# PEER experts: the up and down weights of two keys stored side by side and loaded by one transfer

**Profiler page.** One profiled execution on the slowest core, in us unless ns is written; L12 is line 12 of the kernel. 1 busy time (PEld: TensorE's weight loads), 2 busy tenths in 40 slices (PEclk: granted clock), 3 DMA queues, 4 the chain that ended last, 5 costly groups with the idle time before them and its releaser, 6 DMA issues. The chain is left out here.

```text
span 2817.0 us, 36989 instructions
## 1 busy us (share of the span) xinstructions
PE 2619.3 (93%) x12984; PEld 2186.8 (78%) x12984; DVE 2125.7 (75%) x3809; ACT 1343.8 (48%) x2125; POOL 902.0 (32%) x737
## 2 busy tenths in 40 slices
PE   4899979999999999999999989997898799999995
PEld 3656768888877899999989867866687688888884
DVE  4657658989687888888888866447434799999985
ACT  3224552547533333333333344444333588878884
POOL 2300024776433565655555521002000311122221
PEclk8999989999999999999999999999999799999998
DMA  7730011546799999999999962222212899999994
GB/s 240 265 123 1 31 62 61 164 128 254 291 332 324 363 367 369 364 355 354 348 350 354 334 216 91 90 85 70 90 62 71 291 402 380 369 371 368 367 359 175
DMA packets 281205, 682.53 MB, mean 242 GB/s; under 512 B 57940, under 2 KB 116052, under 8 KB 277848
## 3 DMA queue, kind: packets, MB, share of 16 engines
q1 hardware_dynamic: 221928, 481.31, 47.8%
q0 software_dynamic: 55664, 176.23, 17.5%
q10 hardware_dynamic: 3456, 23.07, 2.0%
HBM read 649.80 MB, written 55.84 MB: 250 GB/s over the span
## 5 line engine op out<-in xcount | busy, mean ns | idle before, releaser
L3498 ACT ACTIVATE ex_w_hi<-expert_raw 128x1024 fp32r<-128x1024 f32 x384 | 375.7, 1073 | 44.3 <-DMA expert_raw<-in_w 21.2
L2143 POOL DMA_INDIRECT got_rows<-in_u_rows,diff x160 | 244.3, 1527 | 219.6 <-DVE got_rows L2237 182.2
L2168 PE MATMUL bank<-v_hi,peer_w_hi 128*128 128x512 f32 x768 | 300.9, 392 | 8.9 <-DVE peer_w_lo L2271 8.8
L3547 DVE TENSOR_TENSOR ex_w_lo<-expert_raw,ex_w_hi 128x1024 fp32r<-128x1024 f32 x256 | 296.1, 1217 | 8.7 <-ACT ex_w_hi L3498 7.3
L2168 PE MATMUL bank<-v_lo,peer_w_hi 128*128 128x512 f32 x768 | 299.9, 390 | 0.0
L2168 PE MATMUL bank<-v_hi,peer_w_lo 128*128 128x512 f32 x768 | 299.5, 390 | 0.0
L2143 POOL DMA_INDIRECT got_rows<-in_expert_v,diff x160 | 218.3, 1364 | 200.7 <-DVE peer_acc L2242 154.4
L2156 PE MATMUL bank<-h_hi,u_hi 128*128 128x352 f32 x736 | 239.4, 325 | 8.3 <-PEq L94 4.8
L2156 PE MATMUL bank<-h_hi,u_lo 128*128 128x352 f32 x736 | 238.2, 324 | 0.0
L2156 PE MATMUL bank<-h_lo,u_hi 128*128 128x352 f32 x736 | 237.4, 323 | 0.0
L2209 ACT ACTIVATE v_hi<-v_in 128x1024 fp32r<-128x1024 f32 x128 | 133.1, 1058 | 210.2 <-PE bank L2168 137.2
(11 more groups left out here) (558 smaller groups left out, 6596.5 us busy)
## 6 DMA issues: line engine op xcount, KB each, us to landing
expert_raw<-in_w SPq DMA_DIRECT2D x384, 512.0 KB, 8.0
v_in<-in_expert_v SPq DMA_DIRECT2D x128, 512.0 KB, 5.9
u_in<-in_u_tiles SPq DMA_DIRECT2D x118, 512.0 KB, 6.1
ada_in<-in_w_ada SPq DMA_DIRECT2D x48, 512.0 KB, 5.0
ring<-in_w_in SPq DMA_DIRECT2D x11, 2048.0 KB, 8.5
gates_by_key<-spread ACTq DMA_DIRECT2D x20, 1024.0 KB, 8.4
gate_in<-gates_by_key SPq DMA_DIRECT2D x320, 64.0 KB
ring<-in_w_out SPq DMA_DIRECT2D x4, 2048.0 KB, 8.4
```

The source lines that it names most:

```text
L2143: pool.indirect_dma_start(out=got[:, n % RINGS, :], out_offset=None, in_=table, in_offset=bass.IndirectOffsetOnAxis(ap=rows_at[:, n % ROWS ...
L2168: last = pe.matmul(g.bank[2 + o][:, :], x[:, par, e, i * P:(i + 1) * P], v[par][:, e, c], start=(first and n == 0), stop=(final and i < FU ...
L3498: act.activation(hi[kind][:, c, :], raw_piece(raw, u * PIECES + c), ACT.Copy).then_inc(s["r_hi"], 1)
L3547: dve.tensor_tensor(lo[which][:, c, :], raw_piece(raw, u * PIECES + c), hi[which][:, c, :].bitcast(F32), ALU.subtract).then_inc(s["r_lo"], 1)
```

**Old kernel.**

- time, median of 3 runs: 2826.53 us (2825.59 to 2828.46)
- span of the profiled execution: 2817.0 us
- its mean granted TensorE clock: 0.971
- PE busy: 2619.3 us (93%)
- DVE busy: 2125.7 us (75%)
- ACT busy: 1343.8 us (48%)
- POOL busy: 902.0 us (32%)
- DMA: 682.53 MB, mean 242 GB/s
- queue q1 (plain transfers): 221928 packets, 481.31 MB, 47.8% of 16 engines
- queue q0 (gathered rows and others): 55664 packets, 176.23 MB, 17.5%

**Task.**

```python
def peer(h, w_query, sub_keys, expert_u, expert_v):
    ...
    eidx = jnp.take_along_axis(cand_idx, pos, axis=-1)
    g = jax.nn.softmax(best, axis=-1)
    ...
        u = expert_u[ib]
        a = jax.nn.gelu(jnp.einsum('thkd,td->thk', u, xb).astype(jnp.float32), approximate=False)
        w = (gb * a).astype(expert_v.dtype)
        return jnp.einsum('thk,thkd->td', w, expert_v[ib])
```

**Patch.** The host stores the up weights of a pair of keys so that a partition's 4 KB of the one key are followed by its 4 KB of the other (`u_pairs`), and a second copy of the down weights in the same manner (`v_pairs`). In the stage `experts` each pair is loaded by one transfer of 1 MB with runs of 8 KB a partition. The transfer waits until the low parts of both keys of the pair before are made, and it has one semaphore, so ScalarE's copy of either key waits for the whole of it. The earlier stages still load key by key, now from `u_pairs`; the first pair of down weights and the first two pairs of up weights of the stage come in the old way. Gathered rows come from the unpaired tables.

```diff
@@ EarlyUp.load (and load_plain, likewise)
-        sp.dma_start(self.u_in[:, n % 2, :], self.g.a["u_tiles"][tile].rearrange("p c e -> p (c e)")).then_inc(self.u_loaded[n % 2], 16)
+        sp.dma_start(self.u_in[:, n % 2, :], self.g.a["u_pairs"][tile // KEYS_A_STEP, :, tile % KEYS_A_STEP].rearrange("p c e -> p (c e)")).then_inc(self.u_loaded[n % 2], 16)
@@ experts, sync
                 def up_in(q):
-                    for e in range(GT):
-                        sp.wait_ge(s["j_ulo"], (q - EQ - 2) * GT + e + 1)
-                        sp.dma_start(u_in[:, e, :], a["u_tiles"][q * GT + e].rearrange("p c e -> p (c e)")).then_inc(opening.u_loaded[e], 16)
+                    sp.wait_ge(s["j_ulo"], (q - EQ - 1) * GT)
+                    sp.dma_start(u_in[:, :, :].rearrange("p g n -> p (g n)"), a["u_pairs"][q].rearrange("p g c e -> p (g c e)")).then_inc(ups_in, 16)
 
                 def down_in(q):
-                    for e in range(GT):
-                        sp.wait_ge(s["j_vlo"], (q - 1) * GT + e + 1)
-                        t = q * GT + e
-                        sp.dma_start(v_in[:, e, :], a["expert_v"][0, t * P:(t + 1) * P, :]).then_inc(opening.v_loaded[e], 16)
+                    sp.wait_ge(s["j_vlo"], q * GT)
+                    sp.dma_start(v_in[:, :, :].rearrange("p g n -> p (g n)"), a["v_pairs"][q].rearrange("e g d -> e (g d)")).then_inc(values_in, 16)
@@ experts, scalar
-                act.wait_ge(opening.u_loaded[e], (q + 1 - EARLY_SPREADING // KEYS_A_STEP) * 16)
+                if q < EQ + AHEAD:
+                    act.wait_ge(opening.u_loaded[e], (q + 1 - EARLY_SPREADING // KEYS_A_STEP) * 16)
+                else:
+                    act.wait_ge(ups_in, (q - EQ - AHEAD + 1) * 16)
...
-                        act.wait_ge(opening.v_loaded[e], (q + 1) * 16)
+                        if q == 0:
+                            act.wait_ge(opening.v_loaded[e], 16)
+                        else:
+                            act.wait_ge(values_in, q * 16)
@@ host
-    out["u_tiles"] = np.ascontiguousarray(out["u_rows"].reshape(PK, PK, DC, P).transpose(0, 3, 2, 1))
+    pairs = PK // KEYS_A_STEP
+    out["u_pairs"] = np.ascontiguousarray(out["u_rows"].reshape(pairs, KEYS_A_STEP, PK, DC, P).transpose(0, 4, 1, 3, 2))
+    out["v_pairs"] = np.ascontiguousarray(out["expert_v"][0].reshape(pairs, KEYS_A_STEP, PK, D).transpose(0, 2, 1, 3))
```

More of the change, by code:

```diff
@@ L1656, in load_plain @@
             sp.wait_ge(self.s["y_up"], 2 * (n - 1))
-        sp.dma_start(self.raw[:, n % 2, :], self.g.a["u_tiles"][n].rearrange("p c e -> p (c e)")).then_inc(self.s[f"y_raw{n % 2}"], 16)
+        sp.dma_start(self.raw[:, n % 2, :], self.g.a["u_pairs"][n // KEYS_A_STEP, :, n % KEYS_A_STEP].rearrange("p c e -> p (c e)")).then_inc(self.s[f"y_raw{n % 2}"], 16)
     def plain(self, pe, n, k):
@@ L1891, in __init__ @@
         self.gates_stored = [g.nc.alloc_semaphore(f"gates_stored{i}") for i in range(2)]
+        self.pair_loaded = [g.nc.alloc_semaphore(f"pair_{n}_loaded") for n in ("ups", "values")]
         self.u_loaded = [g.nc.alloc_semaphore(f"first_ups{e}") for e in range(KEYS_A_STEP)]
@@ L2077, in experts @@
         h_rows = opening.h_rows
+        ups_in, values_in = opening.pair_loaded
         v_hi.append(sb("v_hi1", [P, GT, D], F32R))
```

**Outcome.** Run time went up by 1.0%.

| | before | after |
|---|---|---|
| time, median | 2826.06 us (2822.22 to 2828.46, 4 runs) | 2854.76 us (2850.84 to 2857.69, 4 runs) |
| ratio, 95% interval | 1 | 1.0103 [1.0089, 1.0117] |
| span of the profiled execution | 2817.0 us | 2855.6 us (its own time: 2857.69 us) |
| packets of queue q1 | 221928 | 206520 |
| share of 16 engines that q1's packets took | 47.8% | 47.5% |

The kernel became about 1% slower, by 28.7 us of the medians.

A forecast was written before the change was run, and what follows sets the result against it. In steps with only a `down`, the down weights' loop (load, copy, two subtractions, issue) was to set the pace: 9.8 us instead of 8.65, about 19 us over 16 or 17 steps, so 2845 us, range 2830 to 2858.

The forecast's parts named there:

- Which stretch: Steps with only a `down`, 768 to 912 us: the loss falls here, about 19 us over 16 or 17 steps.
- The loop: Down weights in `v_in`: load, one copy, two subtractions and issue in sequence, 9.8 us a step instead of 8.65.
- The load's 6.0 us: Landing of a pair's 1 MB of down weights: about 6.5 us at 326 GB/s, less some tenths, estimated at 6.0.
- case against itself: Down loads: 1 MB lands in about 4.9 us, loop of 8.7 us hidden, 2827 us; chance of within 0.2%: 0.17.
- What in the joining costs: Down loads: a pair's load starts only after the second subtraction, and its first copy waits for all of it.
- The later steps: From the nineteenth step on: TensorE bounds the stage, copies are made well ahead, nothing is gained or lost.
- the 19 of the sum: Steps with only a `down`: 16 or 17 steps of 9.8 us instead of 8.65 cost about 19 us.
- Longer runs: Down loads: runs of 8 KB may move better and, with pauses of the engines, take some tenths off 6.5 us.

**Why the prediction was right.**

The change made the kernel slower, 2854.76 us against 2826.06, because it joined the two halves of a buffer that has no double. In the steps that have only a `down`, TensorE needs about 8.1 us a step, and the down weights of each key used to go round their own half of `v_in`: load, copy, subtraction, load, the two halves' issues 1.1 to 3.1 us apart. With one transfer a pair, the load starts only after the second key's subtraction, and load, copy and two subtractions follow one another. Such a step went from 8.59 to 9.76 us, 19.9 us over 17 steps of a total of 28.7. With both weights stored by pairs but loaded by key the kernel took 2827.33 us, so the layout isn't the cause. With the downs alone joined it took 2850.91 us, the same 1.03% more; with all joined, but a second buffer borrowed for those steps, it took 2822.71 us against 2826.71 before, and a step 8.10 us.

- **Which stretch.** The prediction put the loss into the steps with only a `down`, from 768 to 912 us of the profile before. About seven tenths of the loss are there. It held.
- **The loop.** The prediction added up the load L, one copy, two subtractions and the issue, L + 1.06 + 2.44 + 0.3 = L + 3.8, with L = 6.0 and so 9.8 us a step. The trace shows 3.48 for all but the load (1.09 to the first subtraction, 2.36 for the two, and the issue 0.03 behind them) and so 6.28 for the load in the mean, 9.76 together. Two small errors cancelled.
- **The load's 6.0 us.** It was reasoned from one steady bandwidth, and it was near the mean partly by luck: eight of 16 loads took 4.7 to 6.0 us and eight 7.1 to 8.0. The prediction's case against itself was that 1 MB lands as fast as half of it did, in 4.9 us, and that such a loop hides under the step. About so short a load came in every second round; the long ones between made the loss.
- **What in the joining costs.** The prediction named both the late start and the first copy's wait for the whole transfer. With two separate transfers, each with its own semaphore, but both issued only after both low parts, the kernel took 2848.58 us and still 9.80 us a step: the late start is enough for the loss. The second copy, which closes the loop, began 7.34 us after the issue in the mean, with the one transfer 7.27.
- **The later steps.** The prediction said that TensorE bounds them, that the copies are made well ahead and that nothing is lost there. This failed in part. The later 44 steps took 711.8 us where they had taken 703.6, so the total was 28.7 us and not the 19 of the sum, near the end of the range. The copies weren't well ahead any more: ScalarE waited 180.3 us for the down loads, where it had waited 43.8. But it waited 151.7 us also in the kernel with the borrowed buffer, whose later steps took 704.1 us, so this wait alone costs nothing. 4.4 of the 8.2 us were lost in the first four of these steps. There one joined up transfer arrived late, as in these lines of the timeline after

```profile
978.64 1.06 ACT L2194 ACTIVATE u_hi<-u_in 128x1024 fp32r<-128x1024 f32 x1 [2.19 <-DMA u_in<-in_u_pairs]
...
980.12 0.53 DVE L2276 TENSOR_TENSOR peer_w_lo<-peer_w,peer_w_hi 128x352 fp32r<-128x352 f32 x1 [2.95 <-ACT peer_w_hi L2223]
...
981.83 0.43 PE L2155 MATMUL bank<-h_hi,u_hi 128*128 128x352 f32 x1 [2.11 <-DVE u_lo L2234]
```

  ScalarE waits for the up weights, its next copy in line comes late, VectorE stands for 2.95 us, and TensorE for 2.11. TensorE's waits for the up weights' low part summed to 9.5 us after, 3.5 before. But with the ups alone joined the later steps took 703.9 us, and with everything joined behind first steps that ran freely 704.1. So joining doesn't cost in the later steps by itself; they lost more only where the first steps ran short. The downs alone joined gave 707.1, two late transfers 708.9, and the kernel stored by pairs but loaded by key 705.2. What carries the shortage over isn't shown, and each of these is one profile.
- **The clock.** The prediction didn't have it. After a pause of 2.32 us the granted clock was 0.55 to 0.60 for 4 us, and four of eight such pauses in the first steps were followed by a lower clock. It lay inside the loop's waits, as ScalarE waited for the load in every one of these steps. With the downs alone joined the clock of 776 to 926 us was 0.99, after the whole change 0.97, and a step took 9.77 and 9.76 us: no cost of the clock shows.
- **Longer runs.** The prediction gave them, together with the pauses of the DMA engines, "some tenths" of the load. In the time they gave nothing: 15,408 packets fewer, and queue q1 took 47.5% of a span of 2855.6 us, 1356 us, where it had taken 47.8% of 2817.0, 1347 us. The page "Perfetto Trace Analysis" of the Trainium skill, section DMA Optimizations, says that batching transfers into larger ones, "e.g., 2KB → 4KB or 8KB", can greatly raise the throughput; it speaks of transfers that start below 2 KB. For the step from 4 to 8 KB this case shows no gain. The next point of that section says that splitting may let some transfers start sooner, where the DMA engines are generally idle. They weren't idle here, 0.96 busy in the first steps before, and splitting paid all the same: by key 2827.33 us, joined 2854.76.

**What to carry to other kernels.**

Before two loads are joined, draw the loop of their buffer: load, each use in order, free, load. Joining adds the second half's last use to it and makes the load longer (here 1.22 us and about 1.4), and it bites in the stage where the consumer's step is shortest, not in the one that fills most of the time. If larger transfers are wanted, give them a second buffer first, from memory that is idle in that stage; with it, landings of 7.0 to 8.8 us cost nothing here, and without it a load of 6.3 us in the mean cost 1%.

**What the runs showed of the hardware.**

- With two transfers of 512 KB issued 0.5 us apart, the copies of the two tiles started 5.85 and 7.34 us after the first issue in the mean; with one transfer of the same 1 MB the first copy started after 6.27 us, when all of it was there. By these starts both transfers were there about a microsecond later than the one.
- The same load of 1 MB took 4.7 to 6.0 us and 7.1 to 8.0 us in turn, in a stretch where gathered rows use the same engines.
- A pause of TensorE of 2.32 us was followed by about 4 us at a granted clock of 0.55 to 0.60, with 7 matmuls in 2 us in place of 11. The length of a pause didn't decide it: after 2.08 us the clock fell, after 2.12 and 2.15 us it didn't, and with the downs alone joined not after 3.28 us. In the kernel before, pauses of up to 1.02 us left it at 1.00.
- With five places in the ring of gathered rows in place of six, VectorE waited 80.7 us for rows whose landing had a median of 6.1 us, against 7.4 us before. The kernel also had a second buffer for the down weights and took 2908.36 us; which of the two did it wasn't isolated.
